# Scoring the cached key pages in groups of two and three units behind every second chunk

**Profiler page.** The page is one execution under the profiler, slowest core; times in us unless marked ns, Lnnn a source line. Parts: engine busy times, 40 slices in busy tenths (PEclk is TensorE's granted clock), DMA queues, the critical chain, the costliest instruction groups (busy, mean ns, idle before and its releaser), DMA issues.

```text
span 1316.9 us, 25359 instructions
## 1 busy us (share of the span) xinstructions
PE 1292.8 (98%) x9672; PEld 1206.5 (92%) x9672; DVE 789.4 (60%) x1303; ACT 600.3 (46%) x979; POOL 189.4 (14%) x303
## 2 busy tenths in 40 slices
PE   9999999999999999999999999999999999999995
PEld 9988777776669999999999999999999999999995
DVE  5658877774437798765565566556556545443434
ACT  4443322343334566654554564455456333333434
POOL 4510000013210030110010001001000500120202
PEclk9999999999999999999999999999999999999998
DMA  9878899989977455555555555555555655555552
GB/s 283 236 212 298 306 379 363 275 288 354 363 279 257 140 156 164 157 172 167 166 154 175 164 157 172 167 167 153 175 164 156 201 163 161 171 162 163 164 171 72
DMA packets 98988, 271.50 MB, mean 206 GB/s; under 512 B 13129, under 2 KB 21394, under 8 KB 98738
## 3 DMA queue, kind: packets, MB, share of 16 engines
q1 hardware_dynamic: 82978, 221.86, 54.7%
q10 hardware_dynamic: 8464, 28.88, 6.6%
q0 software_dynamic: 7424, 19.15, 4.2%
HBM read 264.66 MB, written 5.18 MB: 205 GB/s over the span
## 4 chain that ended last, share of the span: by engine, by line
PE 93%; DVE 3%; DMA 2%; issue 1%; ACT 1%; SPq 0%; ACTq 0%; DVEq 0%
PE G L504 28%; PE G L505 28%; PE G L506 27%; PE A L857 2%; PE A L672 2%; DMA k_ring<-in_kT_cache 1%; DMA raw<-in_w_iq 1%; PE A L772 1%; DVE w_lo L1579 1%; PE A L688 0%; DVE z L1985 0%; PE A L785 0%; ACT w_hi L1154 0%; PE A L599 0%; PE A L829 0%
## 5 line engine op out<-in xcount | busy, mean ns | idle before, releaser
L1579 DVE TENSOR_TENSOR w_lo<-raw,w_hi 128x1024 fp32r<-128x1024 f32 x353 | 436.0, 1235 | 384.4 <-ACT w_hi L1154 383.4
L1154 ACT ACTIVATE w_hi<-raw 128x1024 fp32r<-128x1024 f32 x353 | 372.7, 1056 | 487.9 <-PE G L506 439.9
L504 PE MATMUL G<-x_hi,w_hi 128*128 128x290 f32 (+1 forms) x1664 | 499.6, 300 | 2.6 <-DVE w_lo L1579 1.5
L505 PE MATMUL G<-x_lo,w_hi 128*128 128x290 f32 (+1 forms) x1664 | 494.4, 297 | 0.0
L506 PE MATMUL G<-x_hi,w_lo 128*128 128x290 f32 (+1 forms) x1664 | 491.3, 295 | 0.0
L504 PEld LDWEIGHTS G<-x_hi,w_hi 128*128 128x128 f32 x1664 | 312.3, 188 | 10.7 <-issue 9.5
L505 PEld LDWEIGHTS G<-x_lo,w_hi 128*128 128x128 f32 x1664 | 313.8, 189 | 0.2
L506 PEld LDWEIGHTS G<-x_hi,w_lo 128*128 128x128 f32 x1664 | 312.0, 188 | 0.0
L504 PE MATMUL G<-h_hi,w_hi 128*128 128x288 f32 x704 | 208.6, 296 | 0.0
L505 PE MATMUL G<-h_lo,w_hi 128*128 128x288 f32 x704 | 207.7, 295 | 0.0
L506 PE MATMUL G<-h_hi,w_lo 128*128 128x288 f32 x704 | 207.0, 294 | 0.0
(11 more groups left out here) (339 smaller groups left out, 1359.9 us busy)
## 6 DMA issues: line engine op xcount, KB each, us to landing
raw<-in_w_up SPq DMA_DIRECT2D x176, 512.0 KB, 3.6
raw<-in_w_down SPq DMA_DIRECT2D x88, 512.0 KB, 3.6
k_ring<-in_kT_cache SPq DMA_DIRECT2D x128, 256.0 KB, 4.8
raw<-in_w_in ACTq DMA_DIRECT2D x48, 512.0 KB, 5.0
raw<-in_w_out SPq DMA_DIRECT2D x32, 512.0 KB, 6.3
v_ring_x<-in_v_cache SPq DMA_DIRECT2D x32, 256.0 KB, 5.3
v_ring_x<-in_v_cache POOLq DMA_DIRECT2D x28, 256.0 KB, 6.2
v_ring_p<-in_v_cache SPq DMA_DIRECT2D x20, 256.0 KB, 5.3
```

The source lines that it names most:

```text
L504: pe.matmul(out, hi, xh, start=start, stop=False)
L505: pe.matmul(out, hi, xl, start=False, stop=False)
L1154: act.activation(w_hi[:, c, 0:width], raw[:, c, 0:width], ACT.Copy).then_inc(hi_done, 1)
L1579: dve.tensor_tensor(w_lo[:, c, 0:width], raw[:, c, 0:width], w_hi[:, c, 0:width].bitcast(f32), ALU.subtract).then_inc(lo_done, 1)
```

**Starting point.**

| what | value |
|---|---|
| time, median of 3 (lowest to highest) | 1319.18 us (1318.65 to 1321.47) |
| the profiled execution, its own time | 1318.55 us |
| its span | 1316.9 us |
| TensorE busy, share of the span | 1292.8 us, 98% |
| VectorE busy | 789.4 us, 60% |
| ScalarE busy | 600.3 us, 46% |
| mean DMA rate | 206 GB/s |
| a page of keys, issue to landing | 4.8 us, median of 128 |
| a unit's matmuls run from | 113.5 us to 255.4 us |

**Computes.**

```python
def sample_attention(q, k, v, iq, ik, iw, pos, cache_k, cache_v, cache_idx_k, page_table, topk):
    past_ik = cache_idx_k[page_table].reshape(DB, PAST_LEN, IDX_DIM)
    ik_all = jnp.concatenate([past_ik, ik.astype(past_ik.dtype)], axis=1)
    score = index_scores(iq, iw, ik_all)          # which keys a query may see
    ...
    _, idx = lax.top_k(score, topk)               # topk = 256
    ...
    return sparse_attend(q.astype(k_sel.dtype), k_sel, v_sel, valid)

def sparse_attend(q, k_sel, v_sel, valid):
    s = jnp.einsum('bqgrd,bqkgd->bqgrk', qg, k_sel).astype(jnp.float32) * (Dh ** -0.5)
    s = jnp.where(valid[:, :, None, None, :], s, -jnp.inf)
    p = jax.nn.softmax(s, axis=-1).astype(v_sel.dtype)
    ...
```

**Patch.**

`units_after` returns other units: 14 groups of one to three behind chunks 3, 5, 8, 10, 12, 14, 16, 18, 20, 22, 24, 26, 28 and 29, where there were 26 groups of one or two behind chunks 3 to 6 and 8 to 29. All three engines that call it follow the same list; the units, their order, the ring and everything else are as before.

```diff
 def units_after(i):
 
-    twice = (9, 12, 15, 18, 21, 25)
-    if i < 3 or i == 7 or i > 29:
-        return range(0)
-    first = i - 3 - (i > 7) + sum(d < i for d in twice)
-    return range(first, first + 1 + (i in twice))
+    groups = {3: 1, 5: 2, 8: 2, 10: 2, 12: 3, 14: 2, 16: 3, 18: 2, 20: 3, 22: 2, 24: 3, 26: 3, 28: 2, 29: 2}
+    first = sum(n for at, n in groups.items() if at < i)
+    return range(first, first + groups.get(i, 0))
```

**After the run.** Change in run time: +0.68%.

The changed kernel takes 1328.77 us (median of 4, 1327.62 to 1330.39) against 1318.99 us for the kernel before (median of 4, 1318.65 to 1321.47). The ratio is 1.0068, with a 95% interval of 1.0056 to 1.008: slower by 9.8 us between the medians.

The account below looks back on a forecast made before the run. The prediction took TensorE to bound the stretch and summed 1319.2 - 3 (saved edges) + 3 (waits for counts) + 4 (waits for keys) = 1323 us, expected between 1317 and 1330 us.

Parts of the forecast that it names:

- The saved edges: At the edges of unit groups on TensorE: about 0.25 us saved per group, 3 us for twelve groups fewer.
- The counts: Chunks 4 to 19: six now empty chunks each wait 0.5 us for VectorE's count, 3 us back.
- surplus work elsewhere can't be banked: Chunks 4 to 19: a pair's or triple's surplus can't offset waits at empty chunks, since the count exchange is serial.
- These two cancel: 3 us saved at group edges against 3 us of new waits for counts in chunks 4 to 19.
- The keys: Behind chunk 20: three more units must land at DMA engines already 0.96 busy; 4 us of new waiting on TensorE.
- the earlier order of units 29 to 31: Near the end: with slack, it was to hide part of the 10 us transfer of three units.
- its strongest argument for a faster kernel: Key transfers keep up, the tail's old wait vanishes, only saved edges count: 1316 us; chance 0.13 for faster by over 0.2%.

**Why the prediction was right in its direction and short in its sizes.**

The main cause of the 9.8 us is that the units left the chunks where TensorE had needed them as filling while VectorE counted, and that three of them more were left to the end, where their keys land too late. Between the first sum of counts (chunk 4) and the last pooling map (chunk 31) the changed kernel takes 9.3 us longer. With only the first four units loaded, and all 32 scored from them, the changed grouping still takes 2.9 us longer there than the grouping of before (3.3 us by the medians, 1320.97 against 1317.64 us). The other 6.4 us come with the key transfers: they lengthen the last part, chunks 20 to 31, by 8.06 us in the changed kernel (74.10 against 66.04 us) and by 1.58 us in the kernel before (67.27 against 65.69 us).

**The saved edges, 3 us forecast.** The forecast took 0.25 us for each of twelve groups. No run isolates it. It fits the last part. With the groups of before up to chunk 19 and twelve units in six larger groups behind it, chunks 20 to 31 took 65.66 us, 0.9 us of it a wait for keys; with the twelve units in ten groups and no key transfer they took 65.69 us. So four groups are worth about 0.9 us, an estimate from the two (65.69 - 65.66 + 0.9). In chunks 4 to 19, where a sum follows each group, the timeline gives more: in the kernel before, the matmuls around one unit with its sum start 1.36 us apart and around a sum alone 0.17 us, which with 0.86 us for the unit leaves 0.33 us for a group. So 3 us for all twelve is rather low.

**The counts, 3 us forecast, about 6 us measured.** The mechanism was right: a chunk without a unit gives VectorE less time for the count that TensorE asks for next, and surplus work elsewhere can't be banked. The step that failed is the size, "So each of chunks 9, 11, 13, 15, 17 and 19, now empty, waits 0.5 us: 3 us back", and so "These two cancel". With no key transfer the net loss is 3.3 us; with 3 us saved that makes 6.3 us of new delay, an estimate as far as it rests on the edges. The rows bear it out: TensorE's waits for counts rose from 2.0 us in 5 places to 6.5 us in 15, and each costs about 0.26 us more than the idle time that its row names (the matmuls around a sum start 0.82 us apart with a wait of 0.39 us, 0.17 us apart with none). The 4.5 us of idle time and ten times 0.26 us, less a wait of 0.8 us inside chunk 20 that the kernel before alone has, make about 6 us, an estimate. Behind the empty chunks 9, 11, 13, 15 and 17 TensorE sat idle 0.39 to 0.42 us, so each cost some 0.65 us where 0.5 us was forecast. Behind chunk 19 it sat idle 1.18 us, where VectorE has two more instructions on `sc` and `sel_k` ahead of its count, 0.7 us together. Missed altogether were the sums inside chunks 10, 12, 14 and 16, 0.28 to 0.29 us of idle time each. VectorE rotates a block of keys for 1.9 us before it takes the sum ahead of them; behind chunk 17 it rotates nothing, and the sum inside chunk 18 did not wait. The rotation stood in VectorE's timeline of the kernel before, where a unit hid it. That VectorE's counts bound chunks 4 to 19 is shown by the changed kernel with counts over 32 columns in place of 544: this part fell from 88.44 to 82.72 us.

**The keys, 4 us forecast, 6.4 us measured.** Forecast was that three units more must land behind chunk 20 at DMA engines that are nearly full, and that this leaves 4 us of new waiting. TensorE's wait for keys rose from 1.5 to 5.2 us, 3.7 us, close to that. What the sum lacked is the clock. After a wait of 4.24 us in front of unit 29, TensorE's granted clock stands at 0.50 over 256 to 260 us, which is 1.2 GHz; the unit and the pooling map behind the wait took 5.64 us in place of the 3.22 us that a unit and a pooling map took behind the same chunk in the kernel before, 2.4 us lost. The longer wait and the slower clock are 6.1 of the 6.4 us. The Trainium skill, "TensorE: Matmul & The Clock Gate", Part 1, "What's actually happening", says that an idle TensorE goes back to 1.2 GHz and needs work to reach 2.4 GHz again; the trace agrees, and the kernel before, with its 1.5 us wait, shows 1.00 in every window from 228 to 256 us.

**The order of the store was read backwards.** The pT store writes the pooling state, 668 KB, and the sync engine issues it among the key loads. The forecast counted "the earlier order of units 29 to 31" as a help, and its strongest argument for a faster kernel (1316 us) rested on units 26 to 28 going ahead of this store. They did, but they do so in the kernel before as well, and unit 29 with them; only 30 and 31 stand behind the store there. In the changed kernel 29 stands behind it too, and it is the unit that TensorE waits 4.24 us for. The store's place carries most of the key part: with it issued behind the last keys, chunks 20 to 31 took 5.1 us less and the kernel 1323.68 us. The Trainium skill, "DMA: Bandwidth & Descriptors", "Queues, rings and completion order", says that the sync engine's DMAs share one ring on each DMA engine, which takes its entries in order; the trace agrees, with 10.5 us from issue to landing for the last page of unit 29 behind the store, against 4.7 us for the median page. With the store out of the way, 2.95 us of the 8.06 us are left. The sync engine's issue, which the chain names at length, is not the cause: with the key pages at fixed addresses, so that no page number is read ahead of a load, the last page of unit 29 was issued 1.9 us earlier, and the kernel took 1328.28 us all the same.

**The sum.** 1319 - 3 + 3 + 4 gave 1323 us; with the measured terms, -3 + 6.3 + 6.4, it is 9.7 us and 1328.7 us, which must come near the measured 1328.77 us, since the terms were taken from the same stretches. The range to 1330 us held it. What stays open: how the 2.4 us of clock and the rest of the key part divide if only the wait is shortened, and what makes the wait of 0.97 us in front of unit 27.

**What to carry to other kernels.**

Work that sits between two steps of an exchange with another engine is filling: before it is gathered elsewhere, take the other engine's turn for every gap that it leaves, with what that engine does in between in that very chunk, and not the average. When consumption from a ring is moved later, list again what the loads now queue behind, above all a large store: this one moved 112 GB/s while it drained, where loads reach 380 to 400 GB/s. And where a forecast wait is several microseconds long, price the slow matmuls behind it as well.

**What the runs showed of the hardware that was not expected.**

A single store of 668 KB kept the DMA engines at a share of 1.20 with 112 GB/s moved over 4 us (1.22 and 142 GB/s in the kernel before), where key and weight loads reach 380 to 400 GB/s in the windows beside it. After a TensorE wait of 4.24 us the granted clock was 0.66 over the window of its end and 0.50 over the next 4 us, although TensorE was wholly busy in that next window; after a wait of 4.1 us, with the key pages at fixed addresses, it was 0.57 over the same 4 us; after waits of 1.5 and 1.6 us it stayed at 1.00.
